# Keys and values of a chunked scan turned by VectorE and DRAM in place of TensorE

**Profiler page.** How to read it: one execution, slowest core, us unless ns; L and a number is a source line. 1 busy time by engine, 2 the same in 40 slices (tenths; PEclk the granted TensorE clock), 3 DMA queues, 4 the chain that set the end, 5 groups by cost and what they waited for, 6 DMA issues and landing times.

```text
span 552.4 us, 11359 instructions; the slowest of 8 cores (546.2 to 552.4 us)
## 1 busy us (share of the span) xinstructions
PE 528.5 (96%) x4187; PEld 453.6 (82%) x4187; DVE 230.2 (42%) x656; ACT 120.5 (22%) x359; POOL 62.1 (11%) x80
## 2 busy tenths in 40 slices
PE   5999998999999999999999999999899999999993
PEld 3679666667769996777998899988799999999992
DVE  0035146656578840110046665654324663331014
ACT  0122222212212112201213222243112521111003
POOL 2001127654430000000100000000000000000001
PEclk9999999899999999999999999999999999999998
DMA  7931349525321235141399322226987898989961
GB/s 197 309 107 43 116 116 190 174 77 87 69 56 40 78 102 157 40 144 38 123 242 266 99 60 78 74 78 215 244 297 247 281 291 289 303 292 274 299 218 40
DMA packets 40582, 89.04 MB, mean 161 GB/s; under 512 B 15704, under 2 KB 20740, under 8 KB 40080
## 3 DMA queue, kind: packets, MB, share of 16 engines
q1 hardware_dynamic: 39776, 85.94, 51.5%
q0 software_dynamic: 752, 2.38, 2.7%
HBM read 83.36 MB, written 8.37 MB: 166 GB/s over the span
## 4 chain that ended last, share of the span: by engine, by line
PE 89%; DMA 5%; DVE 2%; issue 2%; ACT 1%; ACTq 0%; DVEq 0%; SPq 0%
PE bank L569 29%; PE bank L1068 14%; PE bank L562 8%; PE bank L1083 6%; PE bank L890 5%; PE bank L597 4%; DMA ring<-in_wu 4%; PE bank L1038 3%; PE bank L753 1%; PE bank L662 1%; PE bank L770 1%; PE bank L780 1%; PE bank L587 1%; PE bank L1030 1%; PE bank L841 1%
## 5 line engine op out<-in xcount | busy, mean ns | idle before, releaser
L569 PE MATMUL bank<-x,ring 128*128 128x343 f32 (+6 forms) x576 | 153.1, 421 | 2.3 <-DMA ring<-in_wu 2.3
L569 PEld LDWEIGHTS bank<-x,ring 128*128 128x128 f32 x576 | 101.4, 191 | 46.0 <-issue 5.5
L1068 PE MATMUL bank<-h,ring 128*128 128x131 f32 x608 | 68.6, 274 | 0.0
L1068 PEld LDWEIGHTS bank<-h,ring 128*128 128x128 f32 x608 | 68.5, 189 | 0.0
L562 PE MATMUL bank<-ring,x 128*128 128x128 f32 (+1 forms) x400 | 46.5, 277 | 0.1
L562 PEld LDWEIGHTS bank<-ring,x 128*128 128x128 f32 x400 | 45.8, 191 | 0.9 <-issue 0.6
L890 PE MATMUL bank<-late_x,ring 128*128 128x131 f32 x320 | 41.7, 279 | 1.5 <-ACT gate_tanh L1258 1.3
L1083 PE MATMUL bank<-hid,ring 128*128 128x131 f32 x352 | 40.9, 275 | 0.3 <-DMA ring<-in_wu 0.3
L1083 PEld LDWEIGHTS bank<-hid,ring 128*128 128x128 f32 x352 | 40.1, 189 | 0.9 <-issue 0.9
L890 PEld LDWEIGHTS bank<-late_x,ring 128*128 128x128 f32 x320 | 37.9, 189 | 2.8 <-issue 1.8
L1989 POOL TENSOR_SCALAR XF<-XF,g_cols 128x128 f32<-128x128 f32 x36 | 30.7, 865 | 21.5 <-DMA XF<-g_rows 21.5
(11 more groups left out here) (299 smaller groups left out, 646.3 us busy)
## 6 DMA issues: line engine op xcount, KB each, us to landing
ring<-in_wu SPq DMA_DIRECT2D x115, 512.0 KB, 5.1
ring<-in_wu SPq DMA_DIRECT2D x16, 384.0 KB, 4.9
XF<-g_rows POOLq DMA_DIRECT2D x9, 256.0 KB, 4.7
x<-in_xT SPq DMA_DIRECT2D x2, 1029.0 KB, 12.7
out_shift<-in_cache SPq DMA_DIRECT2D x2, 1022.0 KB, 11.5
x<-in_xT SPq DMA_DIRECT2D x3, 514.5 KB, 8.8
inverted<-inverse SPq DMA_DIRECT2D x1, 1024.0 KB, 4.4
rows<-vals SPq DMA_DIRECT2D x1, 896.0 KB, 6.0
```

The source lines that it names most:

```text
L569: ins = nc.tensor.matmul(bank[:, 0:n], weights(u, k), src, start=k == 0, stop=k == KT - 1)
L1068: ins = nc.tensor.matmul(bank[:, 0:n], weights(u, k), src[:, k, :], start=k == 0, stop=k == KT - 1)
```

**Starting point.**

- time, median of 3: 552.29 us (552.05 to 553.15)
- profiled execution, its own time: 553.99 us
- its span, slowest core (core 1): 552.4 us (cores 546.2 to 552.4)
- PE busy: 528.5 us, 96% of the span
- PEld busy: 453.6 us, 82%
- DVE (VectorE) busy: 230.2 us, 42%
- ACT (ScalarE) busy: 120.5 us, 22%
- POOL (GpSimd) busy: 62.1 us, 11%
- DMA: 89.04 MB, mean 161 GB/s
- chain that ended last: PE 89%, DMA 5%, DVE 2%, issue 2%, ACT 1%

**Task.**

```python
k, v = _l2norm(silu(conv(k))), silu(conv(v))        # 4 heads, 128 wide
def step(s, xs):                                    # the scan over chunks
    u = u0_ - jnp.einsum('bhid,bhde->bhie', wk_, s)
    o = jnp.einsum('bhid,bhde->bhie', qd_, s) + jnp.einsum('bhij,bhje->bhie', attn_, u)
    s = s * gl_[..., None, None] + jnp.einsum('bhid,bhie->bhde', kd_, u)
    return s, o
gate = jax.nn.sigmoid(proj[..., OFF_GATE:])
merged = gate[..., :D_MODEL] * (o_att @ w_att_out) + gate[..., D_MODEL:] * (o_dn @ w_dn_out)
mix = merged @ w_o
```

**Change tried.** VectorE transposes each chunk of V and K within 32x32 blocks, into one of three slots of `pt`. GpSimd's queue writes the slot to `turned_out` in DRAM, in rows of 2 KB. Reading back, the blocks change places, in pieces of 512 bytes: V in four transfers over the SyncE queue, ahead of the query weights; K chunk by chunk over GpSimd's queue into two slots of `Kb`. All of V is scaled ahead of the scan. TensorE's transposes of K and V are gone, and of the 160 z and gate products 112 stand in the gaps of the scan instead of 80, then 23, 24 and 1 behind it instead of 24, 24 and 32. The attention filler is spread over the gaps in another way. Each semaphore of a removed step is removed too.

```diff
-FILL = [0, 1, 1, 1, 1, 1, 1, 0, 1, 2, 1, 0, 1, 0, 1, 1, 0, 2, 2, 0, 0, 1, 1, 1, 2, 1, 0]
+FILL = [1, 0, 0, 1, 0, 2, 2, 0, 2, 1, 0, 1, 1, 0, 1, 1, 0, 2, 2, 0, 0, 1, 1, 1, 2, 1, 0]
...
+K_SLOTS = 2
+T_SLOTS = 3
...
-GATES_LAST = 10
-GATE_STEPS = [0, 4, 4, 5, 1, 4, 3, 3, 3, 3, 2, 2, 4, 3, 5, 1, 5, 0, 2, 3, 8, 1, 6, 4, 3, 0, 1]
+GATE_STEPS = [8, 4, 13, 5, 5, 4, 3, 5, 1, 4, 0, 0, 6, 5, 8, 3, 5, 0, 0, 5, 16, 0, 1, 5, 3, 1, 2, 23, 24]
 GATES_DONE = {_at: sum(GATE_STEPS[:_n + 1]) for _n, _at in enumerate(GAPS)}
-GATES_DONE |= {"rooted": (GATE_UNITS - GATES_LAST + 3) * KT, "scanned": (GATE_UNITS - 4) * KT, "turned": GATE_UNITS * KT}
+GATES_DONE |= {"rooted": sum(GATE_STEPS[:-1]), "scanned": sum(GATE_STEPS), "turned": GATE_UNITS * KT}
...
-            Kf, Vf = held(early, "Kf", [P, DN_H, ALL * P]), held(early, "Vf", [P, DN_H, ALL * P])
+            Kf, Vf = held(early, "Kf", [P, DN_H, ALL * P]), held(early, "Vf", [P, ALL, DN_H, P])
...
                 Kd = held(zone, "Kd", [P, 2, DN_H, P])
+                Kb = held(zone, "Kb", [P, K_SLOTS, DN_H, P])
...
+        turned_out = nc.dram_tensor("turned_out", (2 * ALL, 4, Q, 4, P), F32)
...
+        def by_head(ap):
+
+            return ap.rearrange("p h k -> p (h k)").rearrange("p (b h f) -> p h b f", b=4, h=DN_H)
+
+        def in_blocks(ap):
+
+            return ap.rearrange("p (b f) -> p b f", b=4)
...
+                if u == FIRST["query"] + 1:
+                    for n in range(T_SLOTS):
+                        sp.wait_ge(block_out[n], 16 * (ALL // T_SLOTS))
+                    for b in range(4):
+                        src = turned_out.ap()[0:ALL, :, :, b].rearrange("c f i e -> i c f e")
+                        sp.dma_start(Vf[block_of(b)].rearrange("p c h k -> p c (h k)").rearrange("p c (f e) -> p c f e", e=P),
+                                     src).then_inc(values_in, 16)
...
-            def keys_turned(n):
-                ch = ORDER[n]
-                if n == 0:
-                    pe.wait_ge(z6_taken, 2)
-                free(6, (kd_ready, n + 1))
-                for hh in range(DN_H):
-                    ins = nc.tensor.transpose(banks[6][:, hh * P:(hh + 1) * P], Kf[:, hh, chunk_cols(ch)], ident)
-                ins.then_inc(kt_done, 1)
-
-            def values_turned(n):
-                ch = ORDER[n]
-                free(6, (vp_ready, n + 1))
-                for hh in range(DN_H):
-                    ins = nc.tensor.transpose(banks[6][:, hh * P:(hh + 1) * P], Vf[:, hh, chunk_cols(ch)], ident)
-                ins.then_inc(vt_done, 1)
...
-                elif u == FIRST["z"] - 3:
-                    keys_turned(0)
-                elif u == FIRST["z"] - 2:
-                    values_turned(0)
...
             for n, ch in enumerate(ORDER):
                 state_read(n)
                 filling((n, 0))
-                if n + 1 < ALL:
-                    keys_turned(n + 1)
                 solve(n)
                 filling((n, 1))
-                if n + 1 < ALL:
-                    values_turned(n + 1)
                 state_update(n)
...
+                if n == 0:
+                    for slot in range(T_SLOTS):
+                        act.wait_ge(block_out[slot], 16 * 2 * (ALL // T_SLOTS))
...
-                    dst = (Kf if tile < 8 else Vf)[:, tile % 4, :]
-                    nc.vector.scalar_tensor_tensor(dst[:, 0:SEQ], thb[:, 0:SEQ], 1.0, src[:, 0:SEQ], ALU.add, ALU.mult)
-                    c, d = SEQ + 3, SEQ
+                    chunks = lambda ap: ap[:, 0:SEQ].rearrange("p (c k) -> p c k", k=P)
+                    dst = (Kf[:, tile % 4, :].rearrange("p (c k) -> p c k", k=P) if tile < 8 else Vf[:, :, tile % 4, :])
+                    nc.vector.scalar_tensor_tensor(dst[:, 0:CHUNKS], chunks(thb), 1.0, chunks(src), ALU.add, ALU.mult)
+                    dst, c, d = dst[:, CHUNKS], SEQ + 3, 0
...
-            def coef(r, ch):
-                return per_head(co[:, r, ch * DN_H:(ch + 1) * DN_H])
+            def turned_blocks(n):
+
+                if n >= T_SLOTS:
+                    dve.wait_ge(block_out[n % T_SLOTS], 16 * (n // T_SLOTS))
+                src = Vf[:, n] if n < ALL else Kf[:, :, ORDER[n - ALL] * P:(ORDER[n - ALL] + 1) * P]
+                nc.vector.transpose(pt[:, n % T_SLOTS].rearrange("p (t h f) -> p t h f", t=4, h=DN_H),
+                                    src.rearrange("p h (t i) -> p t h i", i=Q)).then_inc(turned, 1)
+
+            def weights_by_head(r, ch):
+                return co[:, r, ch * DN_H:(ch + 1) * DN_H].unsqueeze(2).unsqueeze(3).to_broadcast([P, DN_H, 4, Q])
 
             def decayed_keys(n):
-                ch = ORDER[n]
-                dve.wait_ge(kt_done, n + 1)
-                nc.vector.tensor_tensor(Kd[:, n % 2], four(banks[6][:]), coef(7, ch), ALU.mult).then_inc(kd_ready, 1)
+                dve.wait_ge(keys_in[n % K_SLOTS], 16 * 4 * (n // K_SLOTS + 1))
+                nc.vector.tensor_tensor(Kd[:, n % 2].rearrange("p h (b f) -> p h b f", b=4), by_head(Kb[:, n % K_SLOTS]),
+                                        weights_by_head(7, ORDER[n]), ALU.mult).then_inc(kd_ready, 1)
 
             def scaled_values(n):
-                ch = ORDER[n]
-                dve.wait_ge(vt_done, n + 1)
-                nc.vector.tensor_tensor(Vp[ch], four(banks[6][:]), coef(0, ch), ALU.mult).then_inc(vp_ready, 1)
+                part = by_head(Vf[:, ORDER[n]])
+                nc.vector.tensor_tensor(part, part, weights_by_head(0, ORDER[n]), ALU.mult).then_inc(vp_ready, 1)
 
             def residual(n):
 
                 ch = ORDER[n]
                 dve.wait_ge(vp_ready, n + 1)
                 if n == 0:
-                    nc.vector.tensor_scalar(R[:], Vp[ch], -1.0, None, ALU.mult).then_inc(r_ready, 1)
+                    nc.vector.tensor_scalar(R[:].rearrange("p h (b f) -> p h b f", b=4), by_head(Vf[:, ch]), -1.0, None,
+                                            ALU.mult).then_inc(r_ready, 1)
                     return
                 dve.wait_ge(ks_done, n)
                 for hh in range(DN_H):
                     c = ch * DN_H + hh
-                    ins = nc.vector.scalar_tensor_tensor(R[:, hh, :], banks[5][:, hh * P:(hh + 1) * P], cf[:, 0, c:c + 1],
-                                                         Vp[ch][:, hh, :], ALU.mult, ALU.subtract)
+                    ins = nc.vector.scalar_tensor_tensor(in_blocks(R[:, hh, :]), in_blocks(banks[5][:, hh * P:(hh + 1) * P]),
+                                                         cf[:, 0, c:c + 1], by_head(Vf[:, ch])[:, hh], ALU.mult, ALU.subtract)
                 ins.then_inc(r_ready, 1)
...
+            for n in range(2 * ALL):
+                turned_blocks(n)
             pairs_taken(0)
             pairs_taken(1)
             halves_taken(0)
             halves_taken(1)
+            dve.wait_ge(values_in, 16 * 4)
+            for n in range(ALL):
+                scaled_values(n)
             decayed_keys(0)
...
                     decayed_keys(n + 1)
                 filling((n, 1))
-                if n + 1 < ALL:
-                    scaled_values(n + 1)
-                else:
+                if n + 1 == ALL:
                     own_scaled(0)
...
+            for n in range(2 * ALL):
+                pool.wait_ge(turned, n + 1)
+                nc.gpsimd.dma_start(turned_out.ap()[n].rearrange("f i t e -> (f i) (t e)"), pt[:, n % T_SLOTS]).then_inc(
+                    block_out[n % T_SLOTS], 16)
+
+            def keys_back(n):
+
+                if n >= K_SLOTS:
+                    pool.wait_ge(kd_ready, n - K_SLOTS + 1)
+                for b in range(4):
+                    nc.gpsimd.dma_start(Kb[block_of(b), n % K_SLOTS].rearrange("p h k -> p (h k)").rearrange("p (f e) -> p f e", e=P),
+                                        turned_out.ap()[ALL + n, :, :, b].rearrange("f i e -> i f e")).then_inc(keys_in[n % K_SLOTS], 16)
+
+            for n in range(T_SLOTS):
+                pool.wait_ge(block_out[n], 16 * 2 * (ALL // T_SLOTS))
             pool.wait_ge(seg_done, SEG0[FIRST["query"]])
             nc.gpsimd.memset(xmask[:], 0.0).then_inc(zeroed, 1)
             nc.gpsimd.memset(qx[:], 0.0).then_inc(qx_cleared, 1)
+            pool.wait_ge(z6_taken, 2)
+            for n in range(ALL):
+                keys_back(n)
```

More of the change, by code:

```diff
@@ L229, in build @@
             Qf = held(early, "Qf", [P, DN_H, 3 * P])
-            Kf, Vf = held(early, "Kf", [P, DN_H, ALL * P]), held(early, "Vf", [P, DN_H, ALL * P])
+            Kf, Vf = held(early, "Kf", [P, DN_H, ALL * P]), held(early, "Vf", [P, ALL, DN_H, P])
             LT, AT = held(early, "LT", [P, NB, P]), held(early, "AT", [P, 3, DN_H, P])
-            Vp = [Vf[:, :, ch * P:(ch + 1) * P] for ch in range(ALL)]
-            o_sb = Vp[0:3]
-            by_chunk = lambda c0: Vf[:, :, c0 * P:(c0 + 3) * P].rearrange("p h (c k) -> p c h k", k=P)
+            o_sb = [Vf[:, ch] for ch in range(4)]
             with ExitStack() as zone:
@@ L279, in build @@
```

(20 more changed lines are left out.)

**Effect.** Slower: a run takes 1.4% more time than it did.

The kernel after took 557.3 and 562.2 us in two executions, the kernel before 550.2 to 553.2 us in four: a ratio of 1.014 (95% interval 1.011 to 1.017), so the change made the kernel slower. Executions in which one die ran at a lower clock were frequent for both kernels and are left out of every time and ratio here, but the trace of the run without the reads of K and at the old pace is of one, with cores 4 and 5 slowed and the others not. The profiled execution took 562.15 us with a span of 560.6 us on core 2; the eight spans are 549.1 to 560.6 us, mean 552.7, against 549.6 before.

A forecast was written before the change was run, and what follows sets the result against it. TensorE was taken to bound the kernel where the change acts. The terms -7.9 + 1.7 + 1.3 + 1.0 = -3.9 us gave 548.4 us, range 544.6 to 554.0.

The forecast's parts named there:

- TensorE bounds the kernel and the transposes lie on the path: In the scan: TensorE runs almost without gaps, so removing 18 groups of four transposes gains all their 7.9 us.
- Gate weights are wanted earlier: I allow 1 us: In the scan: gate weights are wanted earlier while mask, cache and keys also come in; costs 1 us.
- the moved gate products "add nothing": 32 gate products (7.18 us) moved into the scan from behind it add no time, filling the transposes' place.
- The seam behind the scan: Behind the scan: TensorE waits some 1.7 us for VectorE's odn and oa, then 1.3 us for merge weights.
- The block transposes in VectorE's idle time: Before the scan: 18 block transposes fit VectorE's idle 31.8 us; five rounds of 5.4 us end at about 231 us.
- The path to the slower side: Shared DMA makes rounds 8 us, pairs 5 us late, read-backs delay scan start 4 us: 555 us; chance of slower 0.19.

**Why the prediction was wrong.**

The forecast was 548.4 us, faster, in a range of 544.6 to 554.0; measured were 557.3 and 562.2 us, 1.4% slower than the kernel before.

**The main cause of the outcome:** in the gaps of the scan TensorE does products with gate weights, which come in loads of 512 KB, one for each unit of 8 products. At the second such unit it waits for the weights on every core, 7.0 to 9.1 us (median 8.2), while the change takes 7.9 us of transposes from it, and behind the wait it works at half clock for a while (4.0 us on core 0). Of the wait, by medians of the cores:

- The kernel before had almost no slack at this load: it landed 13.1 us after its issue and was wanted after 13.3.
- The reads of K in pieces of 512 bytes on GpSimd's queue lengthened the landing to 16.8 us. With these reads left out (and the keys' part of the result with them) it was 12.3 us, the wait fell from 8.2 to 4.0 us and the kernel took 1.0015 of the kernel before.
- The gate products moved forward took 2.9 us of the time from issue to first use. Back at the old pace the wait was 5.3 us and the ratio 0.9998.
- At the old pace 11.5 us were left from issue to first use, still 1.8 less than the 13.3 of the kernel before. No experiment divides these. On core 0 three groups of transposes (1.3 us) no longer stand there, and neither does a piece of attention filler of 1.4 us, which the change to `FILL` put elsewhere; short new waits stand in their place.

With the K reads and the new pace both gone, the wait was under 1.0 us on every core and the kernel took 0.9934 of the kernel before (0.991 to 0.996).

**That TensorE bounds the kernel and the transposes lie on the path** was right: 72 instructions went, and on core 0 the sum below closes with 7.9 us for them. Without the reads of K and at the old pace the stretch from the last step of the inverses to the merge was 5.2 us shorter than before. But work taken from TensorE is time gained only as long as nothing else it waits for becomes the limit.

**"Gate weights are wanted earlier: I allow 1 us"** is the step that failed: the term was mis-sized, and it left out that the new transfers lengthen the landing of the weights. I had not looked up when those weights land. The wait was 8.2 us in the median. On core 0, 4.0 us of work at half clock behind it (granted 0.50, 1.2 GHz, before it came back) cost 2.0 us more. I had no term for the clock.

**That the moved gate products "add nothing"** was wrong as well, for the same reason. They cost no more work, but each unit needs 512 KB that must be there first, and the move alone took 2.9 us of the time that the load had until its first use.

**The seam behind the scan** was forecast at 3.0 us: 1.7 for VectorE's work on `odn` and `oa`, 1.3 for merge weights. It was over-sized. On core 0 TensorE waited 0.9 us for `odn`, and the wait for the gates' ScalarE step went from 1.3 to 2.3 us, while 0.8 us of such a wait ahead of the merge went away: 1.1 us more in all. The wait for weights at the merge products grew from 0.2 to 1.2 us in the median of the cores, but as much went away at the products behind them: over both it was 1.2 us before and 1.1 after, in the mean.

**The block transposes in VectorE's idle time** fitted, as forecast, but with little left. The slot writes landed in 4.2 us against the 4.7 assumed, and on core 0 the last was issued at 231.2 us against a forecast of about 231. No core's TensorE waited for the pairs, yet on core 5 they were ready at 239.6 us and wanted at 240.2. On the slowest core, core 2, they were ready at 241.8 and wanted only at 247.0, because TensorE itself was late there: that they fitted on this core was luck. The spread of the inverses (reads that bring their blocks back from DRAM to their places), made while the slots were being written, took 10.9 us on it (at most 6.2 in the kernel before, on any core), TensorE waited 1.4 us for it and then worked at half clock (granted 0.50 from 222 to 228 us). The row in the chain of waits of core 2 (start us, us, what):

```profile
209.65 10.90 DMA LT<-inverted
```

Wait and clock together cost core 2 4.6 us. That the slot writes slowed the spread is not shown; the two only overlap.

**The path to the slower side** was named at 555 us, mostly with other causes: writes that share the DMA with the spread of the inverses, late pairs, and reads of V and K that hold up the start of the scan. Only the slow spread was there, on the one core. The pairs were not late, and leaving out the reads of V changed neither the wait (8.1 us) nor, as far as two executions (558.8 and 562.3 us) tell, the time. It was not the scan's own data that came late but the filler's weights, through the DMA time that the reads of K took and through the earlier use. That the named time lies near the lower measured one, 557.3 us, is luck.

**The sum for core 0:** -7.9 (transposes) + 7.3 (both waits for gate weights) + 2.0 (half clock) + 1.1 (seam) + 0.6 (a wait for the queries' copy, new with the other order of the filler) = +3.1 us. The stretch from the last step of the inverses to the first merge product went from 132.9 to 135.9 us, +3.0, so the sum closes. Core 0 had started this stretch 1.5 us later and took 2.7 us less behind it, so its whole span went only from 548.1 to 549.9, +1.8. The time is that of the slowest core, which was core 1 before (552.4 us) and core 2 after (560.6). Core 2 itself had 550.2 us before: it lost 2.4 us ahead of the inverses, 4.6 at them and 6.9 in the stretch up to the merge, and took 3.5 less behind it. What makes the parts ahead and behind vary stays open.

**What to carry to other kernels.**

Before filler is moved forward, look up the landing of the loads it uses, not their average rate: issue, landing and first use of each. If landing and first use lie within a microsecond (here 13.1 and 13.3 us after the issue), the stage already rests on the DMA, and work removed from TensorE there can come back as a wait, plus the clock that the wait costs. And look whether the DMA has time left in the stretch into which a new transfer is put: here its share was near 1, and a megabyte on another queue lengthened the load beside it by 4.5 us.

**What the runs showed of the hardware that I had not expected.**

- 1.05 MB in 512 packets of GpSimd's queue took 17.7% of 16 DMA engines over 25 us, 4.4 us of them all. The 5.31 MB of SyncE's queue took 82.4%, 20.6 us. A byte of the K reads cost about 1.09 times as much as one of the others (17.7/1.05 to 82.4/5.31). The others are a mix with small packets too, as 1364 of all 2863 were under 2 KB, so this does not show what pieces of 512 bytes cost against large ones.
- A wait of 3.7 us on core 0 of the kernel without the K reads was as well followed by eight instructions in 2.09 us, where the kernel before took 1.16 us for eight: in this place even half the wait cost the clock.
- With the 2.36 MB of V read while the slots were still being written, those writes landed in 5.3 to 7.5 us (each core's median) instead of 3.5 to 4.3.
